# Transposing the second tile on TensorE, with re-ordered loads and a last block in pieces, in a whole decoder layer

**Profile.** How to read it: one execution, slowest core, us unless ns; L and a number is a source line. 1 busy time by engine, 2 the same in 40 slices (tenths; PEclk the granted TensorE clock), 3 DMA queues, 4 the chain that set the end, 5 groups by cost and what they waited for, 6 DMA issues and landing times.

```text
span 2296.3 us, 31830 instructions; the slowest of 8 cores (2287.5 to 2296.3 us)
## 1 busy us (share of the span) xinstructions
PE 2203.7 (96%) x10900; PEld 1030.6 (45%) x10900; DVE 1239.1 (54%) x1965; ACT 574.8 (25%) x870; POOL 374.8 (16%) x436
## 2 busy tenths in 40 slices
PE   3999999999999999999999998999999999999996
PEld 1444344444444555554444443444444444444442
DVE  5307675757575664537777764535353535353514
ACT  3121311111111112145666661111111111111110
POOL 3001111201010110102444431001010101010101
PEclk8999999999999999999999999999999999999998
DMA  9994452535353332725996557303040303040300
GB/s 239 191 177 147 152 161 88 179 89 187 85 168 88 124 109 71 165 73 143 218 236 173 145 138 165 119 28 119 28 120 28 120 28 119 28 120 29 110 1 37
DMA packets 170142, 272.39 MB, mean 119 GB/s; under 512 B 106688, under 2 KB 106816, under 8 KB 169856
## 3 DMA queue, kind: packets, MB, share of 16 engines
q1 hardware_dynamic: 134768, 157.55, 24.7%
q0 software_dynamic: 26576, 97.79, 17.0%
q10 hardware_dynamic: 8640, 15.02, 1.8%
HBM read 207.40 MB, written 75.51 MB: 123 GB/s over the span
## 4 chain that ended last, share of the span: by engine, by line
PE 86%; DMA 4%; DVE 4%; issue 2%; SPq 1%; ACT 1%; POOL 1%; DVEq 0%; another core or an unknown queue 0%; ACTq 0%; POOLq 0%
PE ps L615 48%; PE ps L631 27%; PE ps L844 4%; PE ps L724 3%; PE ps L743 2%; DMA t_xs<-scr_x 1%; DVE t_stt L474 1%; SPq L350 1%; DMA t_W<-adaT 1%; DMA t_xs<-w_out 1%; POOL t_rs L479 1%; PE ps L784 1%; PE ps L764 0%; PE ps L791 0%; SPq L494 0%
## 5 line engine op out<-in xcount | busy, mean ns | idle before, releaser
L615 PE MATMUL ps<-t_hT,t_W 128*128 128x512 bf16 (+1 forms) x5952 | 1239.7, 371 | 19.0 <-DVE t_aT L623 14.8
L615 PEld LDWEIGHTS ps<-t_hT,t_W 128*128 128x128 bf16 x5952 | 581.8, 98 | 675.2 <-issue 36.8
L631 PE MATMUL ps<-t_W,t_aT 128*128 128x512 bf16 x2860 | 623.1, 380 | 5.5 <-DMA t_W<-wdn 3.0
L623 DVE TENSOR_TENSOR t_aT<-ps,t_sg 128x512 bf16<-128x512 f32 (+1 forms) x374 | 247.9, 665 | 568.0 <-ACT t_sg L622 562.1
L622 ACT ACTIVATE t_sg<-ps 128x512 bf16<-128x512 f32 (+1 forms) x374 | 215.4, 578 | 1352.7 <-PE ps L615 1116.3
L631 PEld LDWEIGHTS ps<-t_W,t_aT 128*128 128x128 bf16 x2860 | 279.8, 98 | 344.6 <-issue 10.7
L479 POOL TENSOR_TENSOR t_rs<-t_rs,t_mhalf 128x1 f32<-128x1 f32 x191 | 182.5, 956 | 1527.4 <-DVE t_rs L478 1527.2
L474 DVE BATCH_NORM_STATS2 t_stt<-t_xs 128x6 f32<-128x512 f32 x366 | 252.5, 691 | 47.7 <-DMA t_xs<-scr_x 14.0
L643 DVE TENSOR_TENSOR ps<-ps,t_gate 128x512 f32<-128x512 f32 x122 | 85.0, 697 | 216.1 <-PE ps L631 216.1
L506 ACT ACTIVATE t_hT<-t_hT,t_msc 128x512 bf16<-128x512 bf16 (+1 forms) x136 | 95.6, 782 | 114.6 <-DMA t_hT<-scr_n 114.6
L844 PE MATMUL ps<-t_W,t_aT 128*128 128x512 bf16 x512 | 115.7, 379 | 0.0
(11 more groups left out here) (120 smaller groups left out, 952.6 us busy)
## 6 DMA issues: line engine op xcount, KB each, us to landing
t_xs<-scr_x SPq DMA_DIRECT2D x92, 512.0 KB, 4.4
scr_x<-t_xs POOLq DMA_DIRECT2D x65, 512.0 KB, 3.5
t_xs<-x_c SPq DMA_DIRECT2D x61, 512.0 KB, 4.4
t_xs<-adaT SPq DMA_DIRECT2D x48, 512.0 KB, 4.4
t_W<-wgu POOLq DMA_DIRECT2D x44, 512.0 KB, 10.9
out_c<-t_xs POOLq DMA_DIRECT2D x32, 512.0 KB, 2.9
scr_n<-t_n ACTq DMA_DIRECT2D x57, 256.0 KB, 2.4
t_W<-wdn POOLq DMA_DIRECT2D x22, 512.0 KB, 47.3
```

The costliest lines, as they stand in the source:

```text
L615: ins = e.matmul(ps[:, b + gu, 0:T], lhsT=W[:, o:o + 128], rhs=hT[:, kc, 0:T], start=(kc == 0), stop=(kc == 7))
L623: P.op("dve", lambda e: e.tensor_tensor(out=aT[:, fc, 0:T], in0=ps[:, b + 1, 0:T], in1=sgt[:, i, 0:T], op=ALU.mult), reads=bp(b + 1) + [B_ ...
L631: ins = e.matmul(ps[:, bank, :], lhsT=aT[:, fc, b * 128:(b + 1) * 128], rhs=W[:, o:o + 512], start=(fc == 0), stop=(fc == NFC - 1))
```

**Starting point.**

- time, median of 3: 2307.57 us (2305.53 to 2329.25)
- profiled execution, its own time: 2298.0 us
- its span on the slowest core: 2296.3 us
- TensorE busy: 2203.7 us (96%)
- DVE, ScalarE, GpSimd busy: 1239.1, 574.8, 374.8 us
- mean granted TensorE clock: 0.989 of full speed
- the 32 opening transposes on TensorE: 24.95 to 28.52 us
- mean rate of DMA: 119 GB/s

**Computes.**

```python
x <- LN1(alpha*x + 1/2 * g1 * SwiGLU_1(adaLN(x; c)))
x <- LN2(alpha*x + g2 * W_out [sliding-window attention ++ multi-scale pooling])
x <- LN3(alpha*x + 1/2 * g3 * SwiGLU_2(adaLN(x; c)))
# adaLN(x; c) = LayerNorm(x) * (1 + scale(c)) + shift(c), gates g(c)
# D_MODEL 1024, D_FF 2816, window 128, 8 heads of 64, 2 kv heads
def swiglu(h, w_gate, w_up, w_down):
    return (jax.nn.silu(h @ w_gate) * (h @ w_up)) @ w_down
```

**Patch.**

- The second tile's rows are normalized by `second_rows` into the space of `lng0` and `lnb0`, and TensorE transposes them between the first tile's up and down products; they are modulated straight from PSUM into `hT`, half on ScalarE and half on DVE. The store to `scr_n` and the transposing load of that tile are gone.
- The first feed-forward's later tiles all take `pre_act` (row norms on ScalarE) instead of `pre_gen` (statistics and norm on DVE), from the sixth of the 22 products on.
- `fold_out` loads `w_out` two blocks ahead instead of one. In the first tile of the second feed-forward, `staged` yields ten times once before its first use.
- In the mixer the transposing loads of `hT` are issued earlier, some by a block, and the eight modulations of a tile are split over two blocks; the last tile of the first feed-forward orders its loads and modulations anew; late in the mixer the `x1` rows are fetched one block sooner.
- The last block of all is done by `last_block`: down products in pieces of 512, 256 and 256 columns, the power by Ln and Exp on ScalarE instead of a power on GpSimd, and the output stored in two halves by the sync engine's queue.

```diff
-        def staged(items, use, ahead=2, rest=0, waits=()):
+        def staged(items, use, ahead=2, rest=0, waits=(), hold=0):
...
+                if i == ahead:
+                    for _ in range(hold):
+                        yield
...
-            yield from staged([(w_out_d[(c + 4) % 8], B_none) for c in range(8)], use, 1)
+            yield from staged([(w_out_d[(c + 4) % 8], B_none) for c in range(8)], use, 2)
...
+        def second_rows(blks):
+            pend = deque()
+
+            def use(k, i):
+                stats(xs_t[k], xs.B[k], 4 + i)
+                finish_stats(4 + i, LN_EPS)
+                pend.append((k, i))
+
+            def norm():
+                yield
+                k, i = pend.popleft()
+                normalize(n1_v[i], [B_lng, B_lnb][i // 2], xs_t[k][:], xs.B[k], 4 + i)
+                xs.free.append(k)
...
+        def transposed(rows, tb):
+            tv = [ps[:, b0:b0 + 2, :].bitcast(BF16).rearrange("p a (b n) -> p (a b) n", n=512) for b0 in tb]
+            for q in range(2):
+                def tr(e, q=q):
+                    for j in range(4):
+                        kc = 4 * q + j
+                        for b in range(4):
+                            ins = e.transpose(out=tv[q][:, j, b * 128:(b + 1) * 128], in_=rows[b][0][:, kc * 128:(kc + 1) * 128], identity=ident[:])
+                    return ins
+                P.op("pe", tr, reads=[B for _, B in rows] + [B_const], writes=bp(tb[q], 2))
+            return tv
...
-                    if f == 0 and t == 1:
-                        if fc == 8:
+                    if f == 0 and t and not last:
+                        if fc == (8 if t == 1 else 5):
                             lanes["pre"].append(pre_act(tiles[t + 1], ready))
                     elif fc == (10 if first else max(5, fc0)) and not last:
-                        lanes["pre"].append(pre_gen(f, tiles[t + 1], ready, [(s_page[13], 16)] if first else (), 3 if f == 1 and t == 0 else 1))
+                        lanes["pre"].append(second_rows(tiles[1]) if first else pre_gen(f, tiles[t + 1], ready, [(s_page[13], 16)] if first else (), *((3, 10) if f == 1 and t == 0 else (1, 0))))
...
-                    load_hT(0, tiles[1], 0)
-                    modulate(0, 0, 4, "aaaaaaaa")
-                    bs = [bk.get(2) for _ in range(4)]
-                    for i in range(NFC // 2 - 2):
-                        for b in range(4):
-                            for h in range(2):
-                                down_mm(0, b, h, bs[b] + h, 2 * i, 2 * i + 2)
+                    tb = [bk.get(2) for _ in range(2)]
+                    tv = transposed([(n1_v[i], [B_lng, B_lnb][i // 2]) for i in range(4)], tb)
+                    for j in (0, 2, 1, 3):
+                        for q in range(2):
...
+                    bs = [bk.get(2) for _ in range(2)]
+                    for q in range(2):
+                        bk.free(tb[q], 2)
+                    bs += [bk.get(2) for _ in range(2)]
+                    order = [(i, b) for b0 in (0, 2) for i in range(2) for b in (b0, b0 + 1)]
+                    for i, b in order + [(i, b) for i in range(2, NFC // 2 - 2) for b in range(4)]:
+                        for h in range(2):
+                            down_mm(0, b, h, bs[b] + h, 2 * i, 2 * i + 2)
...
+        def last_block(k, b, blk):
+            finish_lane("post")
...
+            for bank, c0, w in ((b0, 0, 512), (b0 + 1, 512, 256), (b1, 768, 256)):
...
+                P.op("pe", mm, reads=B_aT + B_page[0:11], writes=bp(bank))
...
+            P.op("act", lambda e: e.activation(out=small[:, 0:1], in_=small[:, 4:5], func=AF.Exp), reads=[B_const], writes=[B_const])
...
+            P.op("act", lambda e: e.activation(out=rs[:, s, 1:2], in_=rs[:, s, 0:1], func=AF.Ln), reads=[B_st[s]], writes=[B_rs[s]])
+            P.op("act", lambda e: e.activation(out=rs[:, s, 1:2], in_=rs[:, s, 1:2], func=AF.Exp, scale=-0.5), reads=[B_rs[s]], writes=[B_rs[s]])
...
+            for h in range(2):
...
+                outs.append(P.op("sp", lambda e, v=v, h=h: e.dma_start(out=out_c[blk][:, h * 512:(h + 1) * 512], in_=v), reads=[Bv], dma=s_nn))
...
-                if fc == 10:
+                if fc == 4:
...
                     load_hT(1, [0], 2)
-                if fc == 13:
-                    load_hT(1, nxt_tile[0], 3)
                 if fc == 14:
                     modulate(1, 2, 1, "dddddddd")
-                if fc in (16, 17):
-                    modulate(1, 3, 4, "aaaaaaaa", range(4 * (fc - 16), 4 * (fc - 15)))
+                    load_hT(1, nxt_tile[0], 3)
+                if fc in (19, 20):
+                    modulate(1, 3, 4, "aaaaaaaa", range(4 * (fc - 19), 4 * (fc - 18)))
...
                 load_hT(1, nxt_tile[1], 4)
+                load_hT(1, nxt_tile[2], 0)
...
-            if n + 1 < NOWN:
-                fetch_x1(n + 1)
+            for m in range(n + 1, min(NOWN, n + (3 if n > 10 else 2))):
+                if m not in xk:
+                    fetch_x1(m)
...
+            if t < 6 and i == 3:
+                modulate(1, t % 2, 4, "adadadad", range(4, 8))
...
-            if t < 6 and i == 0:
-                load_hT(1, nxt_tile[t + 2], t % 2)
+            if t < 5 and i == 3:
+                load_hT(1, nxt_tile[t + 3], (t + 1) % 2)
             if t < 6 and i == 2:
-                modulate(1, t % 2, 4, "adadadad")
+                modulate(1, t % 2, 4, "adadadad", range(4))
```

More of the change, by code:

```diff
@@ L302, in build_program @@
         B_n0 = region("n0", 0, D)
+        n1_v = [v[:].bitcast(BF16)[:, i * D:(i + 1) * D] for v in (lng0, lnb0) for i in range(2)]
         x2_v = [W[:, p * PG:(p + 1) * PG].bitcast(F32) for p in (31, 32)]
@@ L507, in modulate, with pre_gen @@
                          reads=rd, writes=[B_H[hb][kc]])
-        def pre_gen(f, blks, done, waits=(), ahead=1):
+        def pre_gen(f, blks, done, waits=(), ahead=1, hold=0):
             a = 2 * f
@@ L529, in pre_gen @@
             src = [(x_c[b], B_none) if f == 0 else (scr_x2[b], B_x2[b]) for b in blks]
-            for _ in staged(src, use, ahead, waits=waits):
+            for _ in staged(src, use, ahead, waits=waits, hold=hold):
                 yield
@@ L535, in pre_gen @@
                 yield from norm()
+        def second_rows(blks):
[9 more added lines that the diff above has]
+                xs.free.append(k)
+            for _ in staged([(x_c[b], B_none) for b in blks], use, 1, waits=[(s_page[13], 16)]):
+                yield
+                if pend:
+                    yield from norm()
+            while pend:
+                yield from norm()
+        def transposed(rows, tb):
[9 more added lines that the diff above has]
+            return tv
         def pre_act(blks, done):
@@ L668, in ffn @@
                     finish_lane("pre")
-                    load_hT(0, tiles[1], 0)
-                    modulate(0, 0, 4, "aaaaaaaa")
-                    bs = [bk.get(2) for _ in range(4)]
-                    for i in range(NFC // 2 - 2):
-                        for b in range(4):
-                            for h in range(2):
-                                down_mm(0, b, h, bs[b] + h, 2 * i, 2 * i + 2)
+                    tb = [bk.get(2) for _ in range(2)]
+                    tv = transposed([(n1_v[i], [B_lng, B_lnb][i // 2]) for i in range(4)], tb)
+                    for j in (0, 2, 1, 3):
+                        for q in range(2):
+                            kc = 4 * q + j
+                            sc, sh = msc[:, 1, kc:kc + 1], msc[:, 0, kc:kc + 1]
+                            rd, v = bp(tb[q] + j // 2) + [B_msc[0], B_msc[1]], tv[q][:, j, :]
+                            if j // 2:
+                                P.op("dve", lambda e, kc=kc, sc=sc, sh=sh, v=v: e.tensor_scalar(out=hT[:, kc, :], in0=v, scalar1=sc, scalar2=sh,
+                                                                                              op0=ALU.mult, op1=ALU.add), reads=rd, writes=[B_H[0][kc]])
+                            else:
+                                P.op("act", lambda e, kc=kc, sc=sc, sh=sh, v=v: e.activation(out=hT[:, kc, :], in_=v, func=AF.Identity,
+                                                                                           scale=sc, bias=sh), reads=rd, writes=[B_H[0][kc]])
+                    bs = [bk.get(2) for _ in range(2)]
[6 more added lines that the diff above has]
+                            down_mm(0, b, h, bs[b] + h, 2 * i, 2 * i + 2)
                     for b in range(4):
@@ L690, in ffn @@
                         tick()
+                if f == 1 and last:
+                    nb -= 1
                 xk = [fetch(f, blks[0])]
@@ L698, in ffn @@
                         down_mm(f, b, 0, bank, 0, NFC)
-                    if b + 1 < nb:
+                    if b + 1 < len(blks):
                         xk.append(fetch(f, blks[b + 1]))
@@ L716, in ffn, with mm @@
                         tick(2)
+                if f == 1 and last:
```

(41 more changed lines are left out.)

**Effect.** Change in run time: -0.74%.

The changed kernel took 2290.94 us (median of 7 runs; the runs of the kernel before that stood beside them had a median of 2305.53). The ratio is 0.9926, with a 95% interval of 0.9896 to 0.9955. Some runs of either kernel were disturbed on one die, and the ratio leaves them out. The profiled execution took 2289.54 us, with a span of 2288.0 us on the slowest core, and TensorE was busy 2198.1 us in it (96%).

The account below looks back on a forecast made before the run. TensorE, busy 2203.7 of 2296.3 us, was taken to bound the kernel, so only its idle stretches could be won. Terms -4 - 7 - 4 - 3 - 1 + 1 = -18 took 2307.6 to 2290 us, 8 in 10 between 2277 and 2301.

Parts of the forecast that it names:

- the mixer: Mixer: loads and modulation spread out there were to gain 1 us.
- the second tile's part: First feed-forward, second tile: 32 transposes add 3.6 us on TensorE, most of 3.0 us of wdn waits goes; about +1 us.
- the tail: After the last matmul: the chain to the store's issue falls from 8.2 to about 4 us; -4 us.
- Second feed-forward, first tile, row statistics held back by ten steps: There the hold lets the load from scr_x2 land, ending TensorE's 6.30 us stop and slower matmuls behind it; -7 us.
- term 2: From the third tile on, ScalarE takes the row norms, against 8.5 us of matmul waits for DVE; -4 us.
- The feared loss: ScalarE's row norms wait for GpSimd, holding up SiLU in six tiles, about 4 us each; 2312 us, no separate chance given.
- `w_out` a block further ahead: Loading w_out one block further ahead was to win 3 of the 3.8 us that matmuls wait for it.

**Why the prediction was right.**

The prediction was 2290 us, a sum of six terms that gave -18 us, and 2290.94 us were measured. **The total was right although two terms of it were wrong**: the mixer lost 11.0 us where a gain of 1 was forecast, and the second tile's part gained 4.5 us where a loss of 1 was forecast. A third, the tail, came to half its size, and the other three near theirs. The outcome is a sum, and its two largest causes are the hold ahead of the second feed-forward's first statistics (6.8 us of gain, shown by taking it away) against the second half of the mixer's modulations placed ahead of a PSUM copy on ScalarE (10.8 us of loss, shown by moving it).

That the total fits so closely is in part luck. The terms are best compared with stages, stretches of the span marked by TensorE's matmuls and taken as medians of the eight cores. The median span fell by 9.1 us (2292.6 to 2283.5), half of the 18. The time is that of the slowest core, and it fell by 14.6 us between the medians. In seven later executions of the kernel before the time lay 3.8 to 16.0 us above the median core's span, and in five of the changed kernel 2.8 to 8.3 us. That the change brings the cores closer together no run shows: with the mixer's modulations whole again the distance was 5.6 to 14.7 us. And the 18 us were taken from 2307.6 us, while the runs beside the changed kernel had 2305.5.

1. *Second feed-forward, first tile, row statistics held back by ten steps: forecast -7.* Measured -8.7 us (57.0 to 48.3, median of eight cores). With the hold taken away (and the norms of term 2 back on DVE, 600 us earlier), the stop of TensorE was there again, 6.23 us on the slowest core, with DVE waiting 13.9 us for a row from `scr_x2`, and the stage took 55.2 us. The mechanism and the size were right. DVE works in order, so a statistic whose row has not landed holds back the SwiGLU products behind it, and those hold the PSUM banks.

2. *DVE freed by row norms on ScalarE: forecast -4.* Measured -3.2 us, all in the seventh tile's gate/up part (62.9 to 59.7), where tiles become three blocks long while the modulation products still run on DVE. With the norms back on DVE that part took 62.5 us. The feared loss, ScalarE waiting for GpSimd and holding up SiLU in six tiles, did not come: the second to sixth tile together took 577.0 us against 577.3, and the seventh's down products with the eighth tile 114.2 in both. (Six tiles of 4 us on top of 2290 would be 2314, not 2312.)

3. *`w_out` a block further ahead: forecast -3.* The wait fell from 3.8 to 0.8 us on the slowest cores, and the ninth tile's gate/up part, where `w_out` is folded, from 69.1 to 65.7 us. No run took this edit back alone, so the cause rests on the wait.

4. *Last block in pieces: forecast -4, from 8.2 us between the last matmul and the store's issue to about 4.* Measured -2.1 us (20.4 to 18.3 from the last matmul to the end). The step that was mis-sized took DVE for free when the last piece was done. It was not: it had worked on the post-norm of the block before until 2.1 us ahead of the last matmul's end, took the pieces from there on, and came to the last piece's gate 1.94 us after TensorE had ended. From that gate to the store's issue it took 4.5 us, so the chain was sized well and the 1.94 us stood in no term. No run took this edit back.

5. *Second tile transposed on TensorE: forecast +1, 3.6 us for 32 transposes less most of 3.0 us of waits for down weights.* Measured -4.5 us (gate/up 73.1 to 71.0, down 42.1 to 39.8). The waits for down weights went, as forecast. Two steps were off. The price of the transposes was read from the opening, where they came every 0.107 us right behind TensorE's idle start; between the products they came every 0.056 us and took 2.0 us. The difference is the clock: with the second tile's store and transposing load added back as traffic that nothing reads, the same transposes came behind a stop of 4.9 us, at a granted clock of 0.50, and took 3.6 us again. And the gate/up part gained 2.2 us, which was not in the sum at all. On the slowest core that part had held 0.9 us of waits for SiLU and as much for `wgu` pages, and neither was there after. Before (first fence), the stores of the normalized rows stood in ScalarE's queue, and a SiLU behind one waited 8.4 us; after (second), none waited longer than 3.9 us for DVE:

```profile
100.78 0.35 ACTq L487 DMA_DIRECT2D scr_n<-t_n  x1
101.30 1.08 ACT L622 ACTIVATE t_sg<-ps 128x512 bf16<-128x512 f32 x2 [8.40 <-DVE t_aT L623]
```

```profile
ACT t_sg L658 <- DVE t_aT L659: 15.0, 5, 3.9
```

With such stores added back, SiLU waited up to 10.4 us, the last row norm came late, TensorE stopped 4.9 us for it, and the part took 75.6 us. How the gain divides between ScalarE's order and the DMA queues freed of that store and transposing load stays open: the last page of down weights landed 2.8 us later with the traffic, but the down part also began 4.5 us later, and no page was late for it.

6. *Mixer: forecast -1.* Measured +11.0 us (293.8 to 304.8), the largest miss. The forecast took the modulations, spread over two blocks, to gain a little. The second half stood between the post-norm's scaling and the copy that frees the PSUM bank of the tile's last value projection. Two modulations, 1.50 us, came ahead of that copy, and the next block's first projection started 0.25 us after it, having waited 1.95 us. Before, the copy came first and the wait was 0.5 us at most. The stops are about half of the loss: all waits of TensorE in the mixer together grew from 8.3 us (11.6 on one core, with a late row) to 13.9 us on every core. The other half is slower matmuls: behind 30 of the 48 stops (six on each of eight cores) the granted clock fell to 0.50, and cores with three, four and five such falls took 304.0, 305.6 and 307.3 us, 1.6 us for each. Behind such a fall 8 projection matmuls took 3.30 us instead of 1.89. With all eight modulations back at the end of the third block, the mixer took 294.0 us, and the kernel 2285.47 (ratio to the kernel before 0.9907, 95% interval 0.9875 to 0.994); with the second half still in the fourth block, but ahead of its attention, the mixer took 294.0 us too. So it is neither the division nor the earlier transposing loads, which both runs kept, but the place in ScalarE's order. Without this loss the median core ended at 2271.3 us instead of 2283.5.

The windows of the mixer on the slowest cores show the mean clock, 0.97 and 1.00: the changed kernel, and then the kernel before (us, TensorE busy, weight loads, DVE, ScalarE, GpSimd, granted clock, DMA share, GB/s). Some matmul records of the first are missing (1745 against 1774), so its busy time reads some 1.5 us low.

```profile
1030.00:1337.00 307.00, 291.44 (x1745) 141.47 (x1772) 224.36 (x347) 192.13 (x262) 123.30 (x115) 0.97 0.67 173
```

```profile
1041.00:1335.00 294.00, 285.56 (x1774) 139.72 (x1772) 225.35 (x347) 191.48 (x262) 123.28 (x115) 1.00 0.74 184
```

A clock that falls behind a stop is what the Trainium skill states in "TensorE: Matmul & The Clock Gate", Part 1: the gate passes half of the pulses, 1.2 instead of 2.4 GHz, when TensorE has been idle. The trace agrees on the level, a granted clock of 0.50 for a stretch behind a stop; 18 of the 48 stops were followed by none.

**What to carry to other kernels.**

On an engine that works in order, work that is "moved to where there is room" has to be judged by what it is put in front of: 1.5 us of modulation ahead of the copy that frees a PSUM bank cost 11 us over six tiles, and the same work ahead of the attention cost nothing. A stop of TensorE is to be priced with the slower matmuls that can follow it, which nearly doubled it here (5.6 us idle, and 1.6 us more for each fall of the clock, three to five of them on a core). For the same reason the price of a product is not to be read right behind an idle stretch: 32 transposes took 3.6 us there and 2.0 us in the stream. And a total that fits proves no term of its sum: read the stages of every core before believing it.

**What had not been expected of the hardware.**

Of 48 stops of the mixer, all within 1.94 to 1.97 us, 30 were followed by a fall of the granted clock to 0.50, and 18 were not. The 32 transposes took 3.6 us behind the idle start and 2.0 us between products. The profile prints a clock of 1.00 for both stretches, but on the slowest core of the changed kernel its first clock record stands at 27.1 us, after most of the opening's transposes, and from there on they came every 0.056 us instead of 0.107. So the lower clock of the opening is read from the spacing, and the 1.00 is no measurement. And single cores now and then get a row late: 10.8 us for one `x1` row on one core of eight, which made it the slowest core of that execution.
